# The last stage of a decoder trunk: another order of the weight items and another place for three late loads

### What is the reference?

```python
def gmlp_branch(u, v, z, ln_g, ln_b, w_s, b_s):
...
    return u * mixed * jax.nn.silu(z), v

def mix_and_norm(x, y_a, o_b, z_b, g_a, g_b, w_o_a, w_o_b, w_out, ln_g, ln_b):
    y_b = o_b.reshape(o_b.shape[:2] + (ATTN_WIDTH,)).astype(x.dtype) * jax.nn.silu(z_b)
    merged = jax.nn.sigmoid(g_a) * (y_a @ w_o_a) + jax.nn.sigmoid(g_b) * (y_b @ w_o_b)
    return layer_norm(DN_ALPHA * x + merged @ w_out, ln_g, ln_b)
...
        q, k, v, z_b, u, v_a, z_a, g_a, g_b = project_in(xp, w_in[l], b_in[l])
        q = rope(q, pos_p)
        k = rope(k, pos_p)
...
            outs.append(dilated_attn_prompt(q[:, :, g], k[:, :, g], v[:, :, g], win, dil))
...
        o_b = merge_dilation_groups(outs)
        y_a, _ = gmlp_branch(u, v_a, z_a, ln_v_g[l], ln_v_b[l], w_s[l], b_s[l])
        xp = mix_and_norm(xp, y_a, o_b, z_b, g_a, g_b, w_o_a[l], w_o_b[l], w_out[l], ln_g[l], ln_b[l])
```

### What does the change do?

Six `ob` items go ahead of the first `out` group where four did, and the last two go ahead of the second group; the transposes of a merged block come two items after its last `ob` item where they came one after. The residual rows are loaded by GpSimd's queue, after the last head's attention and its stores, to the place that q, k and v had, in whole rows of 8 KB. `ln_g` and `ln_b` are loaded behind the last weights on SyncE's queue, to the place of the attention's caches and scores, also in whole rows, with a semaphore of their own that VectorE awaits just ahead of the final scaling.

```diff
@@ -100,7 +100,7 @@
 FRAME = len(ITEMS) // HEADS
 B0 = len(ITEMS)
 OUT = [[("out", 0, j, i) for j in range(QUADS)] for i in range(QUADS)]
-ITEMS += BRANCH_B[0:4] + OUT[0] + BRANCH_B[4:6] + OUT[1] + BRANCH_B[6:8] + OUT[2] + OUT[3]
+ITEMS += BRANCH_B[0:6] + OUT[0] + BRANCH_B[6:8] + OUT[1] + OUT[2] + OUT[3]
 N_ALL = len(ITEMS)
 
 
@@ -211,8 +211,8 @@
         TURNS += [(_n, "va", ITEMS[_n - 1][2])]
     if _n == AT_MIX:
         TURNS += [(_n, "mix", 0), (_n, "mix", 1)]
-    if ITEMS[_n - 1][0] == "ob" and last_of_sum(_n - 1):
-        TURNS += [(_n, "m", ITEMS[_n - 1][2])]
+    if ITEMS[_n - 2][0] == "ob" and last_of_sum(_n - 2):
+        TURNS += [(_n, "m", ITEMS[_n - 2][2])]
 P_TILES = (NEW_TILES, CACHE_TILES)
 TURN_BANK = 4
 
@@ -274,10 +274,15 @@
         wl = at(take(size_of(HALVES, HK, P) // 2), "wl", HALVES, HK, P, dt=BF16)
 
         st, rot, stc = sb("st", 2, KEY_N[0]), sb("rot", KEY_N[0]), sb("stc", KEY_N[0])
-        qT, kT, vT, vK = sb("qT", GROUPS, ROWS), sb("kT", NEW), sb("vT", NEW), sb("vK", NEW_TILES, P)
+        head_places = ("qT", GROUPS, ROWS), ("kT", NEW), ("vT", NEW), ("vK", NEW_TILES, P)
+        head_at_byte = take(sum(size_of(*shape) for _, *shape in head_places))
+        qT, kT, vT, vK = shared(head_at_byte, *head_places)
         attend_at = take(2 * size_of(CACHED) + size_of(KEYS) + size_of(NEW_TILES + CACHE_TILES, ROWS))
         cK, cV, sc, pT = shared(attend_at, ("cK", CACHED), ("cV", CACHE_TILES, P), ("sc", KEYS),
                                 ("pT", NEW_TILES + CACHE_TILES, ROWS))
+
+        xres, = shared(head_at_byte, ("xres", KB, P))
+        lng, lnb = shared(attend_at, ("lng", KB, P), ("lnb", KB, P))
         mask, small, tops = sb("mask", KEYS), sb("small", 4), sb("tops", 4)
 
         yb, ya, za = sb("yb", HEADS, ROWS), sb("ya", HEADS, ROWS), sb("za", HEADS, ROWS)
@@ -303,8 +308,6 @@
 
 
         mhl, m1 = xhl[:, :, :, 0:ROWS], xb[:, :, 0:ROWS]
-        x_places = at(x_at, "x_places", KB, 2, TOK)
-        xres, lng, lnb = (x_places[:, :, part, REST_AT + i * P:REST_AT + (i + 1) * P] for part, i in ((0, 0), (0, 1), (1, 0)))
 
         merged, res = gates[:, 0], gates[:, 1]
 
@@ -331,6 +334,7 @@
         lnv_in, gated, gv_stored, ya_done = sem("lnv_in"), sem("gated"), sem("gv_stored"), sem("ya_done")
         gate_in = [sem("gate_in0"), sem("gate_in1")]
         merge_done, rows_in, o_var, o_sqrt = sem("merge_done"), sem("rows_in"), sem("o_var"), sem("o_sqrt")
+        ln_in = sem("ln_in")
         y_scaled, y_ready, y_stored, vector_done = sem("y_scaled"), sem("y_ready"), sem("y_stored"), sem("vector_done")
 
         def split_of(n, half):
@@ -428,13 +432,11 @@
                     wait_frame(sp, f, ("v",))
                     for g in range(GROUPS):
                         sp.dma_start(v_out[f, :, g], vT[:, own(g)]).then_inc(v_stored, 16)
-                if n == WIDE[-1] + 1 + RING + LEAD:
-
-                    sp.wait_ge(acc_done, WIDE[-1] + 1)
-                    sp.dma_start(xres[0:ROWS], x_rows).then_inc(rows_in, 16)
-                    sp.dma_start(lng[0:ROWS], ln_g.broadcast_to([ROWS, KB, P])).then_inc(rows_in, 16)
-                    sp.dma_start(lnb[0:ROWS], ln_b.broadcast_to([ROWS, KB, P])).then_inc(rows_in, 16)
                 weights(n)
+
+            sp.wait_ge(pv_done, HEADS)
+            sp.dma_start(lng[0:ROWS], ln_g.broadcast_to([ROWS, KB, P])).then_inc(ln_in, 16)
+            sp.dma_start(lnb[0:ROWS], ln_b.broadcast_to([ROWS, KB, P])).then_inc(ln_in, 16)
             for part in range(QUADS):
                 sp.wait_ge(y_ready, part + 1)
                 cols = slice(part * WIDE_COLS, (part + 1) * WIDE_COLS)
@@ -476,6 +478,11 @@
 
             pool.wait_ge(ya_done, 2)
             pool.dma_start(gates[0:ROWS, 1], bias_gates[:, 1].broadcast_to([ROWS, QUADS, WIDE_COLS])).then_inc(gate_in[1], 16)
+
+            pool.wait_ge(pv_done, HEADS)
+            pool.wait_ge(k_stored, 16 * GROUPS * HEADS)
+            pool.wait_ge(v_stored, 16 * GROUPS * HEADS)
+            pool.dma_start(xres[0:ROWS], x_rows).then_inc(rows_in, 16)
 
         @block.tensor
         def _(pe):
@@ -992,7 +999,7 @@
                 j = ITEMS[n][2]
                 out = res[0:ROWS, j]
                 if j == 0:
-                    dve.wait_ge(rows_in, 48)
+                    dve.wait_ge(rows_in, 16)
                 dve.wait_ge(acc_done, n + 1)
                 links.then(v.scalar_tensor_tensor(out=blocks_of(out), in0=xres[0:ROWS, j * QUAD:(j + 1) * QUAD], scalar=ALPHA,
                                                   in1=blocks_of(score[0:ROWS, j]), op0=ALU.mult, op1=ALU.add))
@@ -1049,6 +1056,7 @@
             v.tensor_scalar(rmv[0:ROWS, 1:2], rmv[0:ROWS, 1:2], LN_EPS, None, ALU.add).then_inc(o_var, 1)
             dve.wait_ge(o_sqrt, 1)
             links.then(v.reciprocal(rmv[0:ROWS, 1:2], rmv[0:ROWS, 1:2]))
+            dve.wait_ge(ln_in, 32)
             for j in range(QUADS + 1):
                 if j < QUADS:
                     row = blocks_of(res[0:ROWS, j])
```

### Where does the old version spend its time?

How to read it: one execution, slowest core, us unless ns; L and a number is a source line. 1 busy time by engine, 2 the same in 40 slices (tenths; PEclk the granted TensorE clock), 3 DMA queues, 4 the chain that set the end, 5 groups by cost and what they waited for, 6 DMA issues and landing times.

```text
span 729.1 us, 12664 instructions; the slowest of 8 cores (716.0 to 729.1 us)
## 1 busy us (share of the span) xinstructions
PE 666.3 (91%) x5024; PEld 541.9 (74%) x5024; DVE 541.8 (74%) x773; ACT 463.8 (64%) x584; POOL 13.8 (2%) x19
## 2 busy tenths in 40 slices
PE   3796999899999999979999999999999994988893
PEld 2595998789999999768986689669867972645451
DVE  3686767776688679787784778978887864788888
ACT  5653875478465965486643855886577544876762
POOL 0000012000000000000000000000000000000000
PEclk9987999989999999979998999999999997999997
DMA  8999999999679896999695999998999899999991
GB/s 254 290 244 268 248 302 288 269 297 282 199 230 308 227 307 179 302 261 311 208 336 173 242 323 268 318 292 268 309 294 300 259 253 253 296 296 322 302 341 58
DMA packets 63710, 196.50 MB, mean 270 GB/s; under 512 B 12996, under 2 KB 16452, under 8 KB 63508
## 3 DMA queue, kind: packets, MB, share of 16 engines
q1 hardware_dynamic: 62580, 191.13, 86.6%
q0 software_dynamic: 1072, 4.57, 2.2%
HBM read 193.28 MB, written 2.39 MB: 268 GB/s over the span
## 4 chain that ended last, share of the span: by engine, by line
PE 58%; DMA 17%; DVE 11%; ACT 5%; issue 5%; SPq 3%; DVEq 0%; ACTq 0%
PE acc L491 21%; DMA ring<-in_w_items 17%; PE acc L496 11%; PE acc L493 6%; DVE wl L385 5%; ACT wh L685 4%; PE acc L527 3%; PE acc L528 3%; PE acc L529 3%; PE score L630 3%; PE score L590 1%; SPq L400 1%; DVE rot L884 1%; PE score L618 1%; PE score L613 1%
## 5 line engine op out<-in xcount | busy, mean ns | idle before, releaser
L385 DVE TENSOR_TENSOR wl<-ring,wh 128x1024 bf16<-128x1024 f32 x336 | 404.0, 1222 | 139.0 <-ACT wh L685 136.5
L685 ACT ACTIVATE wh<-ring 128x1024 fp32r<-128x1024 f32 x336 | 346.2, 1053 | 154.6 <-DMA ring<-in_w_items 129.3
L491 PE MATMUL acc<-xhl,wh 128*128 128x144 f32 (+3 forms) x1664 | 319.2, 304 | 22.2 <-DVE wl L385 16.3
L491 PEld LDWEIGHTS acc<-xhl,wh 128*128 128x128 f32 x1664 | 239.3, 193 | 34.5 <-DVE wl L385 14.9
L496 PE MATMUL acc<-xb,wl 128*128 128x72 bf16 (+3 forms) x1664 | 149.2, 234 | 0.0
L493 PE MATMUL acc<-xhl,wh 128*128 128x392 f32 (+1 forms) x384 | 122.2, 330 | 0.0
L496 PEld LDWEIGHTS acc<-xb,wl 128*128 128x128 bf16 x1664 | 94.0, 99 | 24.6 <-issue 5.9
L527 PE MATMUL acc<-wh,xhl 128*72 128x512 f32 x128 | 74.8, 585 | 9.7 <-DVE wl L385 9.7
L493 PEld LDWEIGHTS acc<-xhl,wh 128*128 128x128 f32 x384 | 74.5, 194 | 0.1
L528 PE MATMUL acc<-wh,xhl 128*72 128x512 f32 x128 | 52.1, 407 | 0.0
L529 PE MATMUL acc<-wl,xb 128*72 128x512 bf16 x128 | 50.2, 392 | 0.0
(11 more groups left out here) (132 smaller groups left out, 531.5 us busy)
## 6 DMA issues: line engine op xcount, KB each, us to landing
ring<-in_w_items SPq DMA_DIRECT2D x336, 512.0 KB, 7.1
cK<-in_cache_k SPq DMA_DIRECT2D x8, 448.0 KB, 7.5
cV<-in_cache_v SPq DMA_DIRECT2D x8, 448.0 KB, 8.3
xw<-in_x_t SPq DMA_DIRECT2D x8, 424.0 KB, 10.8
gates<-in_bias_gates POOLq DMA_DIRECT2D x2, 576.0 KB, 8.2
out_k<-kT SPq DMA_DIRECT2D x24, 36.0 KB, 5.6
out_v<-vT SPq DMA_DIRECT2D x24, 36.0 KB, 4.6
wst<-in_w_st POOLq DMA_DIRECT2D x1, 864.0 KB, 11.0
```

The source lines that it names most:

```text
L385: return nc.vector.tensor_tensor(out, src, hi.bitcast(F32), ALU.subtract)
L491: mm(out, wh[:, slot, kk], upper(k), start=k == 0, stop=False)
L685: go(wh[:, s % HALVES], ring[:, n % RING, half], ACT.Copy).then_inc(w_round, 1)
```

### What were the times without the change?

| what | before |
|---|---|
| time, median of 3 runs | 734.42 us (731.73 to 735.86) |
| span of the profiled execution, slowest core | 729.1 us (cores: 716.0 to 729.1) |
| profiled core | core 5 |
| busy PE / DVE / ACT | 91% / 74% / 64% |
| moved by DMA | 196.50 MB, mean 270 GB/s |
| packets of 512 B to 2 KB, from 560 us on | 3456 |
| PE waiting for the merge (L974) from 600 us on | 5.1 us in 2 waits |
| landing of a 576 KB bias load for the gates | 8.2 us |

### What was expected?

From about 588 us to the end of the weights DMA was taken as the bound. Loads removed gain 10.0 us, residual rows cost 1.9, idle DMA returns 1.8: about 10 us, giving 724 us, range 717.5 to 729.5.

### Faster or slower?

Run time went down by 0.82%.

| what | before | after |
|---|---|---|
| time, median | 735.79 us (14 runs) | 729.80 us (14 runs) |
| ratio of the times, 95% interval | | 0.9918 [0.9894, 0.9942] |
| span of the profiled execution, slowest core | 729.1 us (core 5) | 726.8 us (core 3) |
| TensorE waiting for the merge (line 974, now 981) from 590 us on | 5.1 us | none |

The change makes the kernel faster by 0.8%, or 6.0 us of the medians, where 10 us were forecast.

What follows compares the result with a forecast made beforehand.

Steps and rivals of the forecast that it cites:

- The stall: Late in the kernel TensorE stands still 9.7 us for weights; moving the three loads frees 10.0 us of DMA time.
- idle DMA after the stall: Between 614 and 618 us the DMA share is only 0.54; this 1.8 us loss should go too.
- The residual rows: Still loaded ahead of the last weights, but in 8 KB pieces: 0.59 MB at 317 GB/s, costing 1.9 us.
- The order of the items: Takes away up to 5.1 us of TensorE's merge waits; none counted, since weights end those stretches last.
- The step that failed: ln_g and ln_b follow the last weights, taking 3.7 us before the final scaling; no wait expected, no cost counted.
- slack of 7.5 us: Time before the change from the last half of the weights, 713.5 us, to the first final scaling, 721.0 us.
- The way to a slower kernel: The two broadcast loads land successively, 8.2 us each, adding 8.9 us: 737 us; chance of slower 0.04.

### Why the prediction found the gain and missed its size

**What the change gained, and where.** The kernel went from 735.79 to 729.80 us, and the cause is the three late loads: where they stood, they made TensorE stand still in the last attention head, and moving them took 10.8 us off that stretch; where they stand now, they hold up the last weights and give 3.9 us back. With only the loads moved and the order of the items left as it was, the ratio was 0.991 [0.9874, 0.9946]; with only the order changed it was 0.9984 [0.995, 1.0018], no difference that the runs can tell from none. The loads stood in the weight queue in pieces of 512 B. In the trace of the kernel before such a piece took 46.8 ns, so all 3456 held the 16 DMA engines for 10.1 us at 175 GB/s, while 4 KB pieces of the weights took 204 ns (mean of the cores, 640 to 700 us), 321 GB/s. The Trainium skill, "DMA: Bandwidth & Descriptors", section "Specifications", gives 512 B as the least transfer for line rate. The pieces of this case had 512 B and ran at little over half the rate of the weights, so here the measurement decides.

**The stall, right.** The prediction counted 10.0 us of engine time for the loads and 1.8 us of idle DMA after the stall, 11.8 in all. From the issue of the last head's key cache to its first k store the kernel took 41.08 us before and 30.30 after (mean of the cores), a gain of 10.8. The 1.0 us between them lies within the scatter: the stretch took 38.9 to 44.0 us on the cores before, and 43.6 on the core from which the prediction read its rows. After the change it is 30.3 us on all eight cores, and TensorE stands idle for none of it (before for 5.8 to 10.2 us): once the stall is gone TensorE sets the pace there, and no further DMA time can be turned into time of the kernel.

**The residual rows, right as far as the runs can tell.** They were priced at 1.9 us of DMA time in their new place. The packets took 2.3 us of the 16 engines, and leaving this load out as well as the two of the norm brought the last weight 1.6 us nearer, which is hardly more than the 1.2 us by which two executions with the same loads differ in this stretch.

**The order of the items, right.** The prediction counted none of the 5.1 us for which TensorE had waited for the merge. With the new order alone that wait is gone from all cores, 4.7 us of waits for weights have come in its place on the slowest core, and the ratio was 0.9984, whose interval leaves room for a gain of at most 3.7 us: the weights end last in this stretch.

**The step that failed.** The prediction took ln_g and ln_b to run behind the last weights, compared their 3.7 us with a slack of 7.5 us up to the final scaling, and counted no cost because there would be no wait. There is indeed no wait: on core 3 the final scaling starts at 718.75 us and the two loads are down by then. But they are not behind the weights. They are issued while the last halves are still on their way, and in the trace their first packet starts 3.6 us before the last packet of the weights ends (mean of the cores); the packets that start ahead of that end took 2.2 us of the 16 engines. The weights' own packets were slower beside them: in the last 2 us before the end a 4 KB packet took 276 ns, and 165 ns in the kernel without the two loads. What this costs is the 2.6 us that the prediction put at nothing: without the two loads the last weight lands 2.6 us earlier after the k store (91.03 us against 93.63), and with the two loads issued only after the landing it comes at 91.23 us. The queue's order was taken for an order of the transfers. The Trainium skill, "DMA: Bandwidth & Descriptors", section "Two DMAs through the same engine are not ordered", says "Nothing at all orders DMAs across the 16 engines." The 3.6 us of overlap agree with that.

**The sum.** The forecast was -11.8 + 1.9 + 0 = -9.9 us. Measured by stages it was -10.8 + 1.6 + 2.6 = -6.6 us, beside a difference of 6.7 us between the stages of the two profiles and 6.0 us between the medians. Of the 3.3 us by which the forecast was too large, 2.6 are the loads beside the last weights, and 1.0 is the stall; the residual rows came out 0.3 cheaper.

**The way to a slower kernel.** The prediction saw one: the two broadcast loads land late and hold the final scaling. They did not, where the change puts them, but this was in part luck. When they were really behind the weights, issued after the last landing, they came down 8.0 us after it and not 3.7, and the scaling waited for up to 2.5 us. There was no wait in the changed kernel because the loads had started early, beside the weights, and so were down 5.1 us after the last landing (mean of the cores); that early start is what cost the 2.6 us.

**What stays open.** Without the two norm loads the weights hold only 0.39 of the 16 engines in the last 2 us before they are all down, so part of the loads' 2.2 us fell into time in which engines stood idle. How the 2.6 us divide between engines taken and slower packets, no run here tells. With the two norm loads left out the measured ratio fell to 0.9847, 5.2 us under that of the changed kernel, where the stages show 2.3 us. The intervals nearly touch, and no run here tells whether the rest is scatter between executions and chips.

### What carries over to other kernels?

When a transfer is moved off a path that is bound by DMA, price it twice: whether it arrives in time, and what it takes from the transfers that it now runs beside. Being later in the same queue does not put it behind them; a wait for their landing does, and then its own latency has to fit into the slack. When a stall is removed, look for what sets the pace of the stretch next, because the gain ends there.

### What did the runs show of the hardware?

In the changed kernel the two broadcast loads of the norm took 540 ns for a piece of 8 KB, and the residual rows on GpSimd's queue 513 ns, where two 4 KB pieces of weights took 408 ns: whole rows were not faster per byte than 4 KB. Pieces of 512 B, 1 KB and 8 KB of these loads took 46.8, 80.5 and 513 ns, that is 175, 204 and 256 GB/s over 16 engines; the 8 KB figure is of the residual rows alone, beside other weights.
